# Forgetting attention: the prompt's value products with the turned weights as stationary operand, and both attention blocks ended without GpSimd's drain

**Trace summary.** The page is one execution under the profiler, slowest core; times in us unless marked ns, Lnnn a source line. Parts: engine busy times, 40 slices in busy tenths (PEclk is TensorE's granted clock), DMA queues, the critical chain, the costliest instruction groups (busy, mean ns, idle before and its releaser), DMA issues. The chain is left out here.

```text
span 3448.6 us, 53698 instructions
## 1 busy us (share of the span) xinstructions
PE 3274.3 (95%) x21258; PEld 2869.5 (83%) x21258; DVE 1616.1 (47%) x2677; ACT 1098.9 (32%) x2074; POOL 666.1 (19%) x527
## 2 busy tenths in 40 slices
PE   8999899969999999999699989999889999999998
PEld 6887788858899999999488877888768999999997
DVE  5432788854444444444413225666424444444445
ACT  3001677742211221122300016677523112211212
POOL 2221222220121112121111211222221212121211
PEclk9999999989999999999999989999989999999999
DMA  4233777551111111110322346666340111111111
GB/s 159 92 115 107 238 234 234 181 176 56 37 49 36 49 36 49 36 49 13 105 82 69 107 125 213 211 200 208 125 165 25 49 36 49 36 49 36 49 43 55
DMA packets 194136, 343.41 MB, mean 100 GB/s; under 512 B 27104, under 2 KB 110560, under 8 KB 193952
## 3 DMA queue, kind: packets, MB, share of 16 engines
q1 hardware_dynamic: 169776, 302.69, 27.1%
q10 hardware_dynamic: 17024, 28.92, 2.2%
q0 software_dynamic: 7168, 9.45, 0.8%
HBM read 292.44 MB, written 48.57 MB: 99 GB/s over the span
## 5 line engine op out<-in xcount | busy, mean ns | idle before, releaser
L1016 DVE SCALAR_TENSOR_TENSOR h_rows<-m_dn,m_factor,h_rows 128x512 f32<-128x512 f32 x576 | 429.0, 750 | 311.7 <-PE m_dn L147 311.7
L145 PE MATMUL m_dn<-m_wa,m_wb 128*128 128x512 f32 x1152 | 449.3, 390 | 0.5
L147 PE MATMUL m_dn<-m_wa,m_wb 128*128 128x512 f32 x1152 | 448.9, 390 | 0.0
L146 PE MATMUL m_dn<-m_wa,m_wb 128*128 128x512 f32 x1152 | 448.8, 390 | 0.0
L1000 DVE TENSOR_TENSOR m_rows<-m_rows 128x384 f32<-128x384 f32 x192 | 165.6, 862 | 455.3 <-ACT m_rows L889 455.3
L743 POOL TENSOR_TENSOR m_wa<-m_up_raw,m_wa 128x2048 fp32r<-128x2048 f32 x32 | 148.1, 4628 | 743.9 <-ACT m_wa L879 743.9
L745 POOL TENSOR_TENSOR m_wa<-m_dn_raw,m_wa 128x2048 fp32r<-128x2048 f32 x32 | 147.2, 4601 | 645.1 <-ACT m_wa L884 645.1
L145 PE MATMUL m_up<-b_xt_hi,m_wa 128*128 128x384 f32 x768 | 258.6, 337 | 7.4 <-DVE m_wb L1006 4.5
L145 PE MATMUL m_up<-c_xt_hi,m_wa 128*128 128x384 f32 x768 | 258.5, 337 | 7.4 <-DVE m_wb L1006 4.6
L884 ACT ACTIVATE m_wa<-m_dn_raw 128x2048 fp32r<-128x2048 f32 x32 | 61.4, 1918 | 632.3 <-PE m_dn L147 632.3
L147 PE MATMUL m_up<-c_xt_hi,m_wa 128*128 128x384 f32 x768 | 258.0, 336 | 0.0
(11 more groups left out here) (323 smaller groups left out, 6716.0 us busy)
## 6 DMA issues: line engine op xcount, KB each, us to landing
fa_k_tiles<-in_cache_a_k SPq DMA_DIRECT2D x64, 512.0 KB, 3.9
fa_v_tiles<-in_cache_a_v SPq DMA_DIRECT2D x64, 512.0 KB, 5.9
m_up_raw<-in_w_up SPq DMA_DIRECT2D x32, 1024.0 KB, 5.5
m_dn_raw<-in_w_down SPq DMA_DIRECT2D x32, 1024.0 KB, 4.9
fb_v_tiles<-in_cache_b_v SPq DMA_DIRECT2D x64, 512.0 KB, 5.0
fb_k_tiles<-in_cache_b_k SPq DMA_DIRECT2D x32, 512.0 KB, 4.9
h_rows<-in_cache_b_k SPq DMA_DIRECT2D x32, 512.0 KB, 3.9
qkv_w_raw<-in_w_qkv_a SPq DMA_DIRECT2D x24, 512.0 KB, 3.7
```

The lines of the kernel that those rows point to most:

```text
L145: pe.matmul(out, lh, rh, start=start, stop=False)
L146: pe.matmul(out, lh, rl, start=False, stop=False)
L147: return pe.matmul(out, ll, rh, start=False, stop=stop)
L1016: dve.scalar_tensor_tensor(hc, dns[n % 3], r2[:, r:r + 1], hc, ALU.mult, ALU.add).then_inc(s_de, 1)
```

**Starting point.**

- time, median of 3 (lowest to highest): 3449.51 us (3447.38 to 3452.57)
- profiled execution, its own time: 3450.35 us
- its span in the profile: 3448.6 us
- busy over the span: PE, PEld, DVE, ACT, POOL: 95%, 83%, 47%, 32%, 19%
- mean granted TensorE clock: 0.976
- PE busy in 2290 to 2320 us, within `fused_fox`: 29.76 of 30.00 us
- PE busy in 2490.7 to 2507.0 us, the change of blocks behind it: 0.00 of 16.30 us
- DMA share in 2290 to 2320 us: 0.69

**Computes.**

```python
def fox_attend(q, cq, q_pos, k, v, ck, k_pos):
    s = jnp.einsum('bqhd,bkhd->bhqk', q, k, preferred_element_type=jnp.float32)
    s = s * (B_HEAD_DIM ** -0.5)
    bias = jnp.transpose(cq, (0, 2, 1))[..., :, None] - jnp.transpose(ck, (0, 2, 1))[..., None, :]
    mask = k_pos[None, :] <= q_pos[:, None]
    p = jax.nn.softmax(jnp.where(mask, s + bias, NEG), axis=-1)
    return jnp.einsum('bhqk,bkhd->bqhd', p.astype(v.dtype), v)
...
    mix = o.reshape(b, t, B_QK) @ w_o_b[j]
h = h + mix
h = h + sq_relu_mlp(rmsnorm(h, norm_mlp[l]), w_up[l], w_down[l])
```

**Change tried.** In `fused_fox` the turned weights become the stationary operand, and the 64 columns of values of a head stream; the output has the prompt's rows on the partitions, so `rows_back`, its copy `outputs_T` and its banks are gone. In both attention blocks the GpSimd drain at the block's end is left out, and the last stream's rows are stored from SyncE's queue rather than from GpSimd's. The column of head gains of layer A is loaded inside `fused_attention` rather than at the start of `post_phase`, where the order of the first instructions of ScalarE and VectorE is changed.

```diff
 def fused_fox / values
-                for k in range(t + 1):
-                    for m in range(2):
-                        ins = pe.matmul(out[64 * m:64 * m + 64], vr[:, par, k, 64 * m:64 * m + 64],
-                                        wT[kind][:, m, k * P:(k + 1) * P], start=k == 0, stop=k == t)
+                for m in range(2):
+                    for k in range(t + 1):
+                        ins = pe.matmul(out[:, 64 * m:64 * m + 64], wT[kind][:, m, k * P:(k + 1) * P],
+                                        vr[:, par, k, 64 * m:64 * m + 64], start=k == 0, stop=k == t)
                 ins.then_inc(filled, 1)
-
-            def rows_back(n, kind):
-                i, c = use["O", n, kind]
-                pe.wait_ge(s_free[i], c + 1)
-                out, filled = take(("R", n, kind))
-                pe.transpose(out[:, 0, :], oT[:, kind, :], core.ident).then_inc(filled, 1)
...
-        def outputs_T(eng, copy, n, kind):
-            ...
-            copy(oT[:, kind, :], bank[i][:, 0, :]).then_inc(s_free[i], 1)
...
 both attention blocks
-        block = ctx.enter_context(nc.Block())
+        block = ctx.enter_context(nc.Block(no_gpsimd_drain=True))
...
 end of sync's program
+            store_new(sp, NB - 1, s_last)
 end of gpsimd's program
-            store_new(NB - 1)
             for i in range(4):
                 pool.wait_ge(s_od[i], 16 * (2 * SLOTS // 4))
-            pool.wait_ge(s_ost, 128 * NB)
+            pool.wait_ge(s_ost, 128 * (NB - 1))
+            pool.wait_ge(s_last, 128)
...
 fused_attention, sync
+            sp.dma_start(core.head_gain[:], head_gain.rearrange("(p a) -> p a", a=1)).then_inc(core.s_gain, 16)
...
 post_phase, scalar
-                act.dma_start(gcol[:], head_gain.rearrange("(p a) -> p a", a=1)).then_inc(s_g, 16)
                 head_square(0)
+                weight_high(0)
                 head_root(0)
-            weight_high(0)
+            else:
+                weight_high(0)
...
 post_phase, vector
+                weight_scale(0)
                 head_norm(0)
-                weight_scale(0)
+                head_scale(0)
                 weight_scale(1)
-                head_scale(0)
```

More of the change, by code:

```diff
@@ L95, in __init__ @@
         self.lamcol = ctx.enter_context(nc.sbuf_tensor("lamcol", [P, 1], F32))
+        self.head_gain = ctx.enter_context(nc.sbuf_tensor("head_gain", [P, 1], F32))
     def normed_rows(self, ctx, tag):
@@ L616, in post_phase @@
         wa, wb = sb("wa", [P, 4 * 2048], F32R), sb("wb", [P, 4 * 2048], F32R)
-        gcol = sb("gain_column", [P, 1])
+        gcol = core.head_gain
         hs, hm, hr = (sb(f"head_{x}", [P, 2, 8]) for x in ("sums", "mean", "factor"))
@@ L645, in post_phase @@
         s_ow = [sem("ow0"), sem("ow1")]
-        s_g, s_gm, s_hq, s_hm, s_hv, s_hr, s_on, s_tp, s_hi, s_lo = (
-            sem(x) for x in ("gcol", "gain", "hsq", "hmean", "hinv", "hroot", "normed", "turned", "hi", "lo"))
+        s_gm, s_hq, s_hm, s_hv, s_hr, s_on, s_tp, s_hi, s_lo = (
+            sem(x) for x in ("gain", "hsq", "hmean", "hinv", "hroot", "normed", "turned", "hi", "lo"))
         s_osc, s_ohi, s_olo, s_om, s_oe, s_xn, s_sq, s_ms, s_iv, s_rt = (
@@ L953, in weight_scale @@
                 if n == 0:
-                    dve.wait_ge(s_g, 16)
+                    dve.wait_ge(core.s_gain, 16)
                 weights_here(dve, n)
@@ L1136, in bank_uses, with fused_attention @@
     return {key: (i % TR_BANKS, i // TR_BANKS) for i, key in enumerate(uses)}
-def fused_attention(nc, core, tag, q_rows, k_rows, v_rows, k_new, v_new, k_cache, v_cache, o_rows, w_next):
+def fused_attention(nc, core, tag, q_rows, k_rows, v_rows, k_new, v_new, k_cache, v_cache, o_rows, w_next, head_gain):
     with ExitStack() as ctx:
@@ L1183, in fused_attention @@
             sem(x) for x in ("vn", "qdiag", "mx", "dnm", "dexp", "coef", "dv", "do", "ost"))
-        core.s_ahead = [sem(f"ahead{x}") for x in range(4)]
-        block = ctx.enter_context(nc.Block())
+        core.s_ahead, s_last = [sem(f"ahead{x}") for x in range(4)], sem("last_store")
+        core.s_gain = sem("head_gain")
+        block = ctx.enter_context(nc.Block(no_gpsimd_drain=True))
         W0 = C_WIN[0]
@@ L1192, in deep, with store_new @@
             return d // 4, d % 4
+        def store_new(eng, b, done):
+            i, n = use["sel", b]
+            eng.wait_ge(s_free[i], n + 1)
+            rows = o_rows[SEQ + b * NQ:SEQ + (b + 1) * NQ, :].rearrange("q (g j e) -> j q g e", g=2, j=4)
+            for j in range(4):
+                eng.dma_start(rows[j], oo[32 * j:32 * j + NQ]).then_inc(done, 16)
         @block.sync
@@ L1286, in store @@
                 pool.dma_start(o_rows[t * P:(t + 1) * P, n // 4 * P:(n // 4 + 1) * P], ost[:, i % 4, :]).then_inc(s_od[i % 4], 16)
[L1288 to L1293, removed]
             def dup(p, j):
@@ L1324, in _ @@
                     if d % 4 == 0 and d >= 8:
-                        store_new(d // 4 - 2)
+                        store_new(pool, d // 4 - 2, s_ost)
                     if d % 4 == 3 and d // 4 + 1 < NB:
@@ L1329, in _ @@
             store(SLOTS - 1, 1)
-            store_new(NB - 1)
             for i in range(4):
                 pool.wait_ge(s_od[i], 16 * (2 * SLOTS // 4))
-            pool.wait_ge(s_ost, 64 * NB)
+            pool.wait_ge(s_ost, 64 * (NB - 1))
+            pool.wait_ge(s_last, 64)
         @block.tensor
@@ L1834, in fox_uses @@
             uses.append(("O", n - 1, 1))
-            uses.append(("R", n - 1, 0))
         uses += keys(d, 1)
@@ L1841, in fox_uses @@
         uses += scored(d)
-        if n:
-            uses.append(("R", n - 1, 1))
         uses += turned(n, 0, 1)
@@ L1847, in fox_uses @@
             uses += keys(e, 0) + keys(e, 1) + probs(e) + scored(e)
-    uses += [("O", SLOTS - 1, 0), ("O", SLOTS - 1, 1), ("R", SLOTS - 1, 0), ("R", SLOTS - 1, 1)]
+    uses += [("O", SLOTS - 1, 0), ("O", SLOTS - 1, 1)]
     return {key: (i % TR_BANKS, i // TR_BANKS) for i, key in enumerate(uses)}
@@ L1870, in fused_fox @@
         wT = [sb("wT_big", [P, 2, SEQ]), sb("wT_small", [P, 2, HALF])]
-        oT = sb("o_T", [P, KINDS, P])
         ost = sb("o_rows", [P, 4, P])
@@ L1910, in deep, with store_new @@
             return d // 4, d % 4
+        def store_new(eng, b, done):
+            eng.wait_ge(s_do, b + 1)
+            rows = o_rows[SEQ + b * NQ:SEQ + (b + 1) * NQ, :].rearrange("q (g j m e) -> j m q g e", g=2, j=4, m=2)
+            for j in range(4):
+                for m in range(2):
+                    r0 = 32 * j + 16 * m
+                    eng.dma_start(rows[j, m], obd[r0:r0 + NQ, :, 64 * m:64 * m + 64]).then_inc(done, 16)
         @block.sync
@@ L2027, in store @@
                 i, t = 2 * n + kind, tile_of(n, kind)
-                o, u = use["R", n, kind]
+                o, u = use["O", n, kind]
                 pool.wait_ge(s_free[o], u + 1)
                 pool.dma_start(o_rows[t * P:(t + 1) * P, n // 4 * P:(n // 4 + 1) * P], ost[:, i % 4, :]).then_inc(s_od[i % 4], 16)
[L2032 to L2035, removed]
-                    for m in range(2):
-                        r0 = 32 * j + 16 * m
-                        pool.dma_start(rows[j, m], obd[r0:r0 + NQ, :, 64 * m:64 * m + 64]).then_inc(s_ost, 16)
             def dup(p, j):
@@ L2268, in _ @@
                     values(n - 1, 1)
-                    rows_back(n - 1, 0)
                 scores(n, 1, 1)
@@ L2277, in _ @@
                 step_values(d)
-                if n:
-                    rows_back(n - 1, 1)
                 weights(n, 0, 1)
@@ L2289, in _ @@
             values(SLOTS - 1, 1)
-            rows_back(SLOTS - 1, 0)
-            rows_back(SLOTS - 1, 1)
         def weights_out(eng, copy, n, kind, m):
@@ L2521, in _ @@
                 if n:
-                    outputs_T(dve, copy, n - 1, 0)
+                    outputs(n - 1, 0)
                 maximum(n, 0, 1)
                 if n:
-                    outputs(n - 1, 0)
-                    outputs_T(dve, copy, n - 1, 1)
+                    outputs(n - 1, 1)
                 if d < 32:
@@ L2534, in _ @@
                     coefficients(d // 4 - 1)
-                if n:
-                    outputs(n - 1, 1)
                 decode_back(d)
@@ L2541, in _ @@
                     decode_back(e)
-            outputs_T(dve, copy, SLOTS - 1, 0)
             outputs(SLOTS - 1, 0)
-            outputs_T(dve, copy, SLOTS - 1, 1)
             outputs(SLOTS - 1, 1)
@@ L2583, in stream_step @@
         fused_attention(nc, core, "fa", q, kv["ak_p"], kv["av_p"], kv["ak_s"], kv["av_s"], cak, cav, ao,
-                        a["w_o_a"].rearrange("n d e -> (n d) e"))
+                        a["w_o_a"].rearrange("n d e -> (n d) e"), a["subln_a"][0, :])
         with ExitStack() as rows:
```

**Forecast.** TensorE was taken to bound the forgetting attention. Dearer products 63 us, less 19 for turns back and 16 for blocks' ends, gave +28 us, +26 after filled gaps: 3475 us, range 3457 to 3493 us.

**Outcome.** Run time went up by 0.51%.

The changed kernel took 3468.99 us, median of four runs (3462.64 to 3472.86), against 3450.70 us for the kernel before (3447.38 to 3452.57). The ratio is 1.0051 with a 95% interval of 1.0036 to 1.0066: 18.3 us slower. The profiled executions span 3448.6 and 3466.0 us, so 17.4 us is what the two traces have to explain.

What follows compares the result with a forecast made beforehand.

Steps and rivals of the forecast that it cites:

- What bounds: Layer B's forgetting attention: TensorE is busy 29.76 of 30 us, so added work goes almost fully into the time.
- The price of a product: Forgetting attention's 1152 value products: 0.11 us each instead of 55 ns, from the forget gate's row; +63 us.
- The way in which the forecast could have ended faster: Value products: the 128-column load hides behind the stream, 55 ns stays, 35 us saved, about 3415 us; chance of faster 0.10.
- The turns back: Forgetting attention: 64 turns back go, each a 0.20 us wait and 0.14 us load, taken as 0.3 us; -19 us.
- gaps that fill up: Some of the added time fills gaps TensorE has now, taking the sum from +28 to +26 us.
- The blocks' ends: Ends of both attention blocks: drains, earlier gain column and shorter tail together save 16 us.
- the drains: Ends of the attention blocks: without GpSimd's drain, -5 us in layer A and -7 us in layer B.
- the gain column and the tail: The earlier gain column and the shorter tail save -4 us more.

**Why the prediction was right, and where it was right by two errors that met.**

The forecast was 3475 us in a range of 3457 to 3493 us, slower; measured were 3469.0 us.

**What bounds.** The forecast said that TensorE is busy 29.76 of 30 us in layer B's attention, and that what is added to its stream goes almost fully into the time. The direction held. With the old form of the value products put back and everything else as changed, the kernel took 3429.0 us, 20.8 us under the kernel before; the new form alone costs 40 us. **That is the main cause of the slowdown: a value product now loads all 128 columns of the array, and the load sets its pace.** 28 of them take 3.24 us where they took 1.75 us, 110 ns instead of 55 ns from start to start, although they stream 64 columns instead of 128. But the busy share hid something. The durations of neighbouring matmuls overlap (0.27 us each at distances of 0.055 us), so a stream of loads that stands still for 0.17 us leaves TensorE "busy".

**The price of a product.** It was read from the forget gate's products, which load 128 columns, stream 16, and start 0.11 us apart, and it was right: 110 ns, and +63 us over 1152 instructions. Two runs showed that it is the load. With 64 loaded columns and the same stream, an instruction takes 57 ns; with 128 loaded and 16 streamed, 108 ns. The way in which the forecast could have ended faster, that the load hides behind the stream, has no support in either. The section on LDWEIGHTS in "TensorE: Matmul & The Clock Gate" of the Trainium skill gives the load in ns as the number of columns over 1.2. Worked out from that, an estimate is 107 ns for 128 columns and 53 ns for 64; the traces agree with 108 to 112 ns and 57 to 58 ns. The 55 ns of the old form are something else, the average over instructions that start in pairs, 6 ns apart, with a pair every 109 ns.

**The turns back.** Forecast were 64 of them at 0.3 us, -19 us. This is the term that was mis-sized: without them, and with the old products kept, the kernel took 3425.5 us against 3429.0 us with them. That is 3.5 us, within the noise of the two medians; the attention's stretch is 5.3 us shorter in the trace. The forecast booked the 0.20 us of idle time ahead of each turn as the turn's own. It wasn't: those 12.9 us moved to the instructions that follow, and idle time in front of the small tiles' scores grew from 5.5 to 10.6 us, that in front of the turning of the weights from 0.4 to 7.7 us.

**What was left out.** The old products loaded 64 columns amid neighbours with 128, and at both ends of each of their 64 blocks the loads stood idle, 10.9 us in all ahead of the products and 10.6 us behind them. In the changed kernel both are gone (0.2 us and none up to 2505 us). These 21 us are why 63 us of dearer products came out as 43.5 us of time. The forecast allowed 2 us for gaps that fill up. That a change between 128 and 64 loaded columns costs time in itself was shown by two runs in which no wait was added. In the one that loads only 64 columns for most products, single loads start 257 ns apart where the width falls and 206 ns where it rises, instead of 110 and 58 ns: 0.15 us a change. The one that splits one product of each block into two of 64 columns has the same 0.15 us, and took 11.3 us more (12.8 us of the attention's stretch). At the ends of the old form's blocks the distance is 308 ns, 0.20 us more than between full loads. So the change of width is shown to be the cause of about three quarters of it; whether the rest is the two heads' alternation, the switch of which operand is loaded, or the semaphore waits that stand at those places, wasn't separated.

**The clock.** The forecast had no term for it. In the changed kernel the first 32 value products ran at a granted clock of 0.50 (1.2 GHz) and took 6.93 us, where 32 later ones take 3.68 us; TensorE had waited 4.8 us for keys just before. From the first of them to the small tile's products it is 10.56 us, 5.0 us more than later at 1.00. The kernel before, too, came out of such a wait (4.1 us), but the clock was 0.91 in its ten microseconds; the same stretch cost it 4.67 us, 0.6 us more than later, and in the two kernels with the old products and changed ends 1.9 and 2.0 us more. So the clock adds about 4 us to the attention's 39.5 us, and about 3 us to the price of the new form. The first block took 6.8 to 7.1 us in all four traces where it loads 128 columns, one of them with one product in halves, and 2.6 to 3.7 us in the three with the old form. Why the clock stays low there is argued from these rows alone; no run tested it.

**The blocks' ends.** Forecast were -5 and -7 us for the drains and -4 us for the gain column and the tail, measured in the traces 7.6 and 14.2 us, and 0.8 us for what follows in layer A. With the drains kept and the stores moved, layer A's end was as long as before, 12.5 us, and layer B's 12.7 us instead of 17.0 us. So the drain cost 7.6 us in layer A and 9.9 us in layer B, and another 4.3 us in layer B were the eight stores of the last stream on GpSimd's queue, which had come behind everything else and took 4.0 us to issue. Of the 4 us for the gain column and the tail only 0.8 us can be found, no more than stretches differ by that the change doesn't touch. The forecast's 16 us were 6 us too few.

Together, in the traces: the attention was forecast at 63 us less 19 us for turns and 2 us for gaps, 42 us, and came to 39.5 us. Its parts are 63 us, less 5 us for turns, less 21 us for changes of width, and 4 us more for the clock, 41 us, with 2 us left open. The ends are 22 us and not 16 us. The forecast of +26 us came near +18 us because the idle time that it wrongly gave to the turns was about what the changes of width gave back. That is luck: the turns were priced about four times too high, and the term that replaced them wasn't in the sum.

**What to carry to other kernels.**

Price a matmul by its load as well as by its stream, and take the longer. Here 128 loaded columns took 0.11 us with 16, 64 or 128 streamed behind them, and 0.23 us with 512 (layer B's projections). Swapping the operands to halve the streamed columns doesn't pay where the new stationary operand's load is what sets the distance: 64 streamed float32 columns behind a load of 128 cost twice what 128 behind a load of 64 had cost, with two heads in the two halves of the array. To find the price, look in the trace for a row with the new shape's wide operand and little of the other, and take the distance between starts, not the duration of one.

Idle time that the profile shows ahead of an instruction belongs to the place in the stream, not to the instruction: before it is booked as a saving, ask what will stand in that place. Runs of matmuls with one loaded width are worth keeping together; each change cost 0.15 us in two runs, and 0.20 us in the old form.

When several parts of a change pull different ways, time them apart: the ends of the blocks alone, with the old products, gave a kernel of 3429.0 us, 0.6% under the one before.

**What the runs showed of the hardware that was not expected.**

- A change between 128 and 64 loaded columns holds up the stream of loads for 0.15 us, with no wait in the program at that place: single loads start 257 to 259 ns apart where the width falls and 203 to 206 ns where it rises, against 110 to 112 ns between whole and 58 ns between half ones.
- Where 64-column loads alternate between the two halves of the array, instructions start in pairs 6 ns apart, a pair every 109 ns (the old form's value products, 128 streamed columns each). Where all of them go to one half, as in the run with most products at 64 loaded columns, they start singly, every 58 ns.
- TensorE's granted clock fell with the engine busy all the time. When most value products streamed 16 columns instead of 64 behind the same load, TensorE and its loads were busy 10.00 and 9.81 of 10 us, and the clock was 0.66 in such stretches, with matmuls at half pace behind the products (seven turns in 1.70 us, where seven take 0.93 to 0.98 us at the full clock). With 64 streamed columns the same stretches ran at 1.00. Between 2150 and 2450 us the rows at half the clock, 1.2 GHz instead of 2.4 GHz, stand in or just behind a row of 28 or 32 such products. Less to stream made the kernel 25 us slower, in one run.
- GpSimd's drain at a block's end was 7.6 us and 9.9 us during which every engine stood still. The stores ahead of it took 2.0 us and 4.0 us to issue.
